# An FP32 transformer kernel: 448 bytes of space before the upper weight parts of the experts, and constant products put elsewhere

**Profile.** The page is one execution under the profiler, slowest core; times in us unless marked ns, Lnnn a source line. Parts: engine busy times, 40 slices in busy tenths (PEclk is TensorE's granted clock), DMA queues, the critical chain, the costliest instruction groups (busy, mean ns, idle before and its releaser), DMA issues. The chain is left out here.

```text
span 2103.9 us, 28949 instructions
## 1 busy us (share of the span) xinstructions
PE 1971.3 (94%) x10110; PEld 1554.5 (74%) x10110; DVE 1624.5 (77%) x1848; ACT 1229.7 (58%) x1317; POOL 272.7 (13%) x168
## 2 busy tenths in 40 slices
PE   7979899967999999999999999999999898989898
PEld 5657688745887878788887878788888576667776
DVE  6552541478999999999999999999999665644786
ACT  4434432225677777777777777777777434643551
POOL 0102044001011111110201111110111200000100
PEclk9989999988999999999999999999999999999999
DMA  6232233356999999999999999999999642001221
GB/s 210 61 99 62 67 99 100 140 204 251 315 383 379 369 389 366 388 373 381 367 388 361 385 373 380 381 370 385 371 380 366 218 101 80 21 31 61 61 65 78
DMA packets 201645, 518.45 MB, mean 246 GB/s; under 512 B 22102, under 2 KB 81662, under 8 KB 201228
## 3 DMA queue, kind: packets, MB, share of 16 engines
q1 hardware_dynamic: 191388, 482.70, 62.7%
q0 software_dynamic: 9360, 34.08, 6.2%
q10 hardware_dynamic: 832, 0.80, 0.1%
HBM read 494.43 MB, written 28.88 MB: 249 GB/s over the span
## 5 line engine op out<-in xcount | busy, mean ns | idle before, releaser
L1836 PE MATMUL bank<-moe_upper,x_hi 128*128 128x512 f32 x1536 | 628.3, 409 | 2.0 <-DVE x_hi L1988 2.0
L1838 PE MATMUL bank<-moe_upper,x_hi 128*128 128x512 f32 x1536 | 608.2, 396 | 0.0
L1911 ACT CAST moe_upper<-beyond 128x2048 fp32r<-128x2048 f32 x192 | 366.0, 1907 | 154.4 <-PE bank L1838 151.2
L1994 DVE TENSOR_TENSOR beyond_lower<-beyond,moe_upper 128x2048 fp32r<-128x2048 f32 x192 | 436.5, 2287 | 21.9 <-ACT moe_upper L1911 20.0
L1838 PEld LDWEIGHTS bank<-moe_upper,x_hi 128*128 128x128 f32 x1536 | 290.4, 189 | 70.3
L1836 PEld LDWEIGHTS bank<-moe_upper,x_hi 128*128 128x128 f32 x1536 | 288.9, 188 | 72.2 <-issue 2.2
L1837 PE MATMUL bank<-beyond_lower,x_hi 128*128 128x512 f32 x768 | 303.7, 395 | 0.0
L1911 ACT CAST moe_upper<-mixed_t 128x2048 fp32r<-128x2048 f32 x96 | 183.0, 1907 | 83.8 <-PE bank L1838 77.1
L1994 DVE TENSOR_TENSOR above_lower<-above,moe_upper 128x2048 fp32r<-128x2048 f32 x96 | 219.4, 2287 | 10.2 <-ACT moe_upper L1911 8.6
L1994 DVE TENSOR_TENSOR mixed_t_lower<-mixed_t,moe_upper 128x2048 fp32r<-128x2048 f32 x96 | 218.3, 2287 | 11.3 <-ACT moe_upper L1911 11.2
L1911 ACT CAST moe_upper<-above 128x2048 fp32r<-128x2048 f32 x96 | 183.0, 1907 | 66.2 <-PE bank L1838 66.2
(11 more groups left out here) (617 smaller groups left out, 3368.0 us busy)
## 6 DMA issues: line engine op xcount, KB each, us to landing
beyond<-in_w_exp_in_dram SPq DMA_DIRECT2D x128, 1024.0 KB, 7.4
mixed_t<-in_w_exp_in_dram SPq DMA_DIRECT2D x64, 1024.0 KB, 7.7
above<-in_w_exp_in_dram SPq DMA_DIRECT2D x64, 1024.0 KB, 7.5
beyond<-in_w_exp_out_dram SPq DMA_DIRECT2D x64, 1024.0 KB, 8.6
mixed_t<-in_w_exp_out_dram SPq DMA_DIRECT2D x32, 1024.0 KB, 6.8
above<-in_w_exp_out_dram SPq DMA_DIRECT2D x32, 1024.0 KB, 9.0
ahead<-in_w_in_dram SPq DMA_DIRECT2D x23, 512.0 KB, 5.2
ahead<-in_w_in_dram SPq DMA_DIRECT2D x3, 1536.0 KB, 7.0
```

What stands on the lines that cost most here:

```text
L1836: nc.tensor.matmul(to, hi[:, f, :], upper[u][:, t, cols], start=f == 0 and not biased, stop=False)
L1838: done = nc.tensor.matmul(to, lo[:, f, :], upper[u][:, t, cols], start=False, stop=f == NK - 1)
L1911: nc.scalar.copy(upper[h % SPLIT][:, :, :], ring[s][:, :, :]).then_inc(hi_ready, 1)
L1994: nc.vector.tensor_tensor(lower[s][:, :, :], ring[s][:, :, :], upper[h % SPLIT][:, :, :].bitcast(F32), ALU.subtract).then_inc(lo_ready, 1)
```

**Timings so far.**

- device time, median of 3 runs: 2108.65 us
- range of the runs: 2104.05 to 2108.72 us
- the profiled execution's own time: 2105.66 us
- its span: 2103.9 us
- mean granted TensorE clock: 0.974
- PE, DVE, ACT busy: 1971.3, 1624.5, 1229.7 us

**Reference program.**

```python
def first_block(x, ...):
    h = layer_norm(x, ln_in_g, ln_in_b)
    ...
        m = gated_mixer(h, ...)
        h = layer_norm(DEEPNORM_ALPHA * h + m, ln1_g[l], ln1_b[l])
        f = moe_ffn(h, w_router[l], b_router[l], w_exp_in[l], b_exp_in[l], w_exp_out[l], b_exp_out[l])
        h = layer_norm(DEEPNORM_ALPHA * h + f, ln2_g[l], ln2_b[l])
    return h
```

**Patch.** A buffer `spacing` of 448 bytes in each partition is allocated between `onehot` and what comes next in the stages of the experts and the closing stage; nothing reads or writes it. `moe_upper0` so moves from 180480 to 180928 (704 above a multiple of 2048), and `combine_up` from 189248 to 189696 (1280). Three constant products of 512 columns are added after the transposes of the stage that turns the attention's heads, constant products of 512 and 384, and of 512 and 256 columns, after the two groups of transposes in the last expert, and of the five constant products before the closing norm's transposes two are left.

```diff
--- before.py
+++ after.py
@@ -1123,6 +1123,8 @@
                 for i in range(NT):
                     last = nc.tensor.transpose(k.bank[c][:, i * P:(i + 1) * P], o[:, i, c * P:(c + 1) * P], k.ident)
                 last.then_inc(transposed, 1)
+            if values is not None:
+                keep_busy(nc, k, 7, (512,) * 3)
 
     k.heads.counted(transposed=tiles, ready=1 if heads else 0)
 
@@ -1874,6 +1876,7 @@
                 pe.wait_ge(x_lo_ready, rest * 2 + 6)
                 for half in range(2):
                     transpose_half(half, rest * 2 + 3 + half)
+                    keep_busy(nc, k, 0, (512, (384, 256)[half]))
                 pe.wait_ge(y_sb, rest * 2 + 2)
                 pe.wait_ge(a_lo_ready, rest * 2 + 4)
                 outputs(rest * PIECES + LAST, [slot(0, 0, n) for n in range(4)])
@@ -2144,7 +2147,7 @@
                     nc.tensor.matmul(to, r.onehot[:, i * P:(i + 1) * P], r.y[:, half], start=False, stop=True)\
                         .then_inc(summed, 1)
             pe.wait_ge(var_ready, t0 + 1)
-            keep_busy(nc, k, 3, (512,) * 5)
+            keep_busy(nc, k, 3, (512, 512))
             pe.wait_ge(normed, (m + 1) * NT)
             for c in range(4):
                 turn(c)
@@ -3324,6 +3327,7 @@
             r.share, r.out_bias = rsb("share", [P, NT, 3, NE]), rsb("out_bias", [96, D], F32R)
 
             (r.y, r.y_lower), r.onehot = overlaid(nc, moe, "y", [P, D]), rsb("onehot", [P, 512])
+            rsb("spacing", [P, 112])
             r.ring, r.lower = ([
                 x[:, 4 * s:4 * s + 4, :].rearrange("p (a b) t -> p a (b t)", a=2) for x in (first, second) for s in range(2)]
                 + [third[:, 2 * FF * s:2 * FF * s + 2 * FF].rearrange("p (a b) -> p a b", a=2) for s in range(LOADED - 4)]
```

**Outcome.** New time over old: 0.9861, so faster.

The changed kernel takes 2077.61 us (median of 4 runs, 2075.64 to 2079.59) against 2106.35 us for the kernel before on the same chip (2103.51 to 2108.72): a ratio of 0.9861, 95% interval 0.9848 to 0.9874. The profiled execution took 2075.64 us, its span is 2073.8 us, its mean granted clock 0.974, as before.

The account below looks back on a forecast made before the run. The prediction took TensorE to bound the expert stage, with VectorE close behind. From 2108.65 us it took 26 us for the experts' products and 4 us for the constant products: 2078 us, range 2069 to 2105.

Parts of the forecast that it names:

- The sum: Whole kernel: 2108.65 us less 26 us in the expert stage and 4 us for constant products, about 2078 us.
- The bound: Expert stage, 640 to 1000 us: TensorE bounds at clock 1.00, busy throughout, with VectorE busy 343.53 of 360 us.
- The cause: Expert products: upper parts at 256 instead of 704 past a multiple of 2048 make 0.2333 us instead of 0.2267 us.
- The one inexact step: Expert stage and values projection: every operand but the experts' upper parts was said to stand at 704.
- The size of it: Expert stage: 4608 products gain 0.0067 us each, 31 us in all.
- The wait for VectorE: Expert stage: VectorE's 343.53 us against about 350 us turns some gain into waits, so 26 us were counted.
- The constant products: Head turning, last expert and before the closing norm: added or removed constant products return 4 us together.
- In the turning of the heads: Ahead of L134: three new constant products in 5.23 us of idle keep the clock up, returning about 2 us.
- The last expert: Last expert: pairs of constant products before 1.96 us of idle may return 1 to 2 us.
- In the closing stage: Before the closing norm: three of five constant products go, 4.3 us at most, 1 us counted.
- a slower VectorE: Expert stage: equal places slow VectorE's subtractions 6%, products stay 0.2333 us, about 12 us lost, 2121 us; slower: 0.05.

**Why the prediction was right in its time, and where its steps were off.**

The main cause: in the expert stage TensorE sets the pace, and its FP32R products (the partial products of which each FP32 product is made) came every 0.2330 us while the upper weight parts stood at another offset in the partition than the tokens and the ring, and every 0.2271 us once they stood alike. 4608 products x 0.0059 us are 27 us, and with the 448 bytes alone the stage took 26.8 us less and the kernel 2082.2 us instead of 2105.43 us. With the constant products alone it took 2106.09 us, no change.

Point by point:

- The sum. It was 2108.65 less 26 and 4 us, which is 2078.65 and was put down as 2078. The 2108.65 us were the median of three runs; with a fourth it is 2106.35 us. So 30 us were forecast to go and 28.7 us went, and that the two times differ by less than 1 us is partly luck.
- The bound. The prediction took TensorE at full clock as the bound of the experts, with VectorE close behind. That held: after the change TensorE is busy 360.00 of 360 us, at a granted clock of 1.00, and VectorE 349.94 us.
- The cause. It compared the experts' 0.2333 us with 0.2267 us in the values projection and laid the difference to the place of the upper parts. That held, and it is the relative place: with 512 bytes instead of 448 the kernel took 2106.92 us, with all operands moved by the same 64 bytes 2081.06 us. Before the change, an absolute place that is slow would have fitted the two samples as well. Which operands have to agree was tried apart. With the ring, which holds the lower weight parts, 64 bytes above tokens and upper parts, the experts' products came every 0.2320 us. With the tokens' parts 64 bytes below everything else they came every 0.2289 us; in the stage that merges the two attention branches, where the tokens' parts are the moving operand, that same shift took the distance from 0.2268 to 0.2333 us. The one inexact step is that all operands stood at 704: the buffers do, but a product reads 128 columns of the tokens as its stationary operand, and these blocks start 512 bytes apart, at 704, 1216, 1728 and 192 above a multiple of 2048. In the changed kernel the products with the blocks 4 to 7 of an expert come every 0.2267 us at each of the four places (over 400 pairs for each block between 640 and 1600 us), so for the stationary operand it is enough that the offset above a multiple of 512 bytes agrees.

  Neither ScalarE nor VectorE is needed for the slow pace. In this stretch of the kernel before, both stand still, and TensorE makes its last expert products:

```profile
1662.00:1667.00 5.00, 5.00 (x23) 4.00 (x23) 0.00 (x0) 0.00 (x0) 0.00 (x0) 1.00 0.93 370
```

```profile
1662.28 0.40 PE L1836 MATMUL bank<-moe_upper,x_hi 128*128 128x512 f32 x1
...
1666.48 0.40 PE L1836 MATMUL bank<-moe_upper,x_hi 128*128 128x512 f32 x1
```

  The first fence is the busy time of the engines, the second the timeline of PE, both of the kernel before. Eighteen products take 4.20 us there, 0.2333 us each, with nothing but DMA traffic beside them. In the changed kernel the last expert products, from 1630 to 1637 us, start 0.227 us apart.
- The size of it. The 31 us for the pace came from two samples of nine products, at start times given to 0.01 us; over the whole stretch the distance fell by 0.0059 us and not by 0.0067 us, so this term is worth 27 us.
- The wait for VectorE. 5 us were taken off for new waits, since VectorE seemed to have no room. This step failed. After the change TensorE has no idle time in the stretch from 640 to 1000 us, and before the products with the upper parts it idled 0.3 us in the whole kernel; VectorE went from 95% to 97% busy and did not stop it. That 31 less 5 us comes to 26 us, near the 26.8 us by which the stage was shorter with the 448 bytes alone, is two errors that cancel.
- The constant products. 4 us were counted. Added without the 448 bytes they brought nothing that can be measured (ratio 0.9999, 0.9990 to 1.0009, so at most 2 us). On top of the 448 bytes they seem to be worth more: the changed kernel stands at 0.9861 (0.9848 to 0.9874) of the kernel before and the one with the space alone at 0.9885 (0.9867 to 0.9902), some 5 us apart with intervals that overlap a little. The traces place about half of that: 0.6 us in the turning of the heads, 0.9 us in the last expert, 1.0 us in the closing stage. The rest was not located, so the size of this term stays open.
- The same products stage by stage. In the turning of the heads, the time from the first transpose to the first product of the next projection (L134 with `band_upper`) went from 20.27 to 19.77 us, a quarter of the 2 us counted; it was 19.74 us with the constant products alone and 20.32 us with the space alone. The last expert, from its last transposes to its last product, went from 16.52 to 15.00 us, as counted; with the space alone it was 15.91 us, so 0.6 us of it came from the space. In the closing stage little or nothing was gained: from the last expert product to the first product with `combine_up` it took 27.33 us before, 26.81 us after, 27.81 us with the constant products alone, and 27.77 us with the space alone. The transposes now start 23.25 us after the last expert product instead of 24.29 us, but take 3.67 us, at half clock, instead of 1.91 us.
- The rival that would have made the kernel slower, a slower VectorE, did not come: its subtraction takes 2286 ns for 2048 columns, 2287 before.

Why the clock gave back so little in the stage that turns the heads is in the granted clock of the changed kernel, in busy time by stretch:

```profile
core 0: us, PE busy (x) PEld busy (x) DVE busy (x) ACT busy (x) POOL busy (x), PEclk, DMA share, GB/s
150.00:153.00 3.00, 1.18 (x5) 1.04 (x6) 1.08 (x2) 0.00 (x0) 0.00 (x0) 1.00 0.01 4
153.00:154.00 1.00, 1.00 (x4) 0.77 (x4) 0.00 (x0) 0.00 (x0) 0.00 (x0) 0.54 0.75 210
154.00:156.00 2.00, 2.00 (x7) 1.51 (x6) 0.00 (x0) 0.00 (x0) 0.00 (x0) 0.50 1.17 325
156.00:158.00 2.00, 2.00 (x9) 1.65 (x8) 0.00 (x0) 0.00 (x0) 0.00 (x0) 0.88 0.40 97
```

The constant products kept it at 1.00 across the idle time, and the products started at full pace at 151.82 us; then the clock fell to 0.50 all the same, from about 153.1 us to 156.5 us, after 2.66 us of idle. Before, the products started at 0.50, at 153.06 us, and it lasted to about 157.7 us. The fall was moved and shortened, not avoided. It does not always come. The kernel with all operands moved by 64 bytes has the same constant products and 2.65 us of idle behind them, and its clock stayed at 1.00:

```profile
153.00:156.00 3.00, 0.74 (x2) 0.00 (x0) 2.42 (x5) 0.34 (x1) 0.00 (x0) 1.00 0.00 0
156.00:158.00 2.00, 1.60 (x7) 1.37 (x8) 0.10 (x1) 0.00 (x0) 0.00 (x0) 1.00 0.14 32
158.00:161.00 3.00, 3.00 (x15) 2.49 (x14) 0.00 (x0) 0.00 (x0) 0.00 (x0) 1.00 1.09 322
```

There the way from the first transpose to the next projection took 18.12 us, the whole 2 us that the prediction counted. Of the six traces with these constant products it is the only one; in the other five the clock fell and the way took 19.74 to 19.95 us. No run shows what decides between the two. The Trainium skill, in "TensorE: Matmul & The Clock Gate", under "What's actually happening", has the clock gated by how busy TensorE has been recently; the trace of the changed kernel agrees in that the fall comes after an idle time, and products at work did not prevent it.

What the runs leave open is the mechanism within the memory. In the kernel before, all three distances between expert products were long: 0.2336 us from an upper to a lower part as moving operand, 0.2326 us from lower to upper, and 0.2328 us between two products that both read upper parts (medians 0.234, 0.231 and 0.232 us, over 437 to 477 pairs each). So it is not the change from one moving operand to the other alone that costs. Nor is it known why stationary operands 64 bytes below the moving ones cost 0.0018 us in the experts, and those 64 bytes above them 0.0065 us in the merge stage. For two moving operands, equality above 512 bytes without equality above 2048 was not tried, and in the experts the operands that stood apart did so by 64 bytes, or by 448 downwards; other distances were not tried.

**What to carry to other kernels.**

Where one stage is bound by TensorE, compare the start-to-start distance of equal products between stages before looking for waits: here 0.2330 against 0.2267 us, with no idle time on TensorE in the stage's middle, was 27 us in 4608 products, and it went away with 448 unused bytes. Let the buffers of all operands of such a product, moving and stationary, start at the same offset above a multiple of 2048 bytes; blocks of the stationary one may lie multiples of 512 bytes further on. Check this again after each new small buffer, since 64 bytes more took the whole gain back. Constant products that keep the clock up may return little where some idle time remains behind them (0.5 us in five traces here, 2 us in one); measure them apart from the rest, and on top of the rest as well.

**What the runs showed of the hardware that was not expected.**

- The pace of FP32R products with 512 columns at full clock depends on where their operands start relative to one another. In the experts it was 0.2271 us alike, 0.2289 us with the stationary operand 64 bytes below the moving ones, 0.2320 us with the lower parts among the moving operands 64 bytes off, 0.2330 us with the upper parts off. In the merge stage it was 0.2268 us alike and 0.2333 us with the stationary operands 64 bytes above the moving ones. All these starts are multiples of 64 bytes; the Trainium skill, in "SBUF — State Buffer", under "Operand start alignment", asks for multiples of the element size only, and calls this legality and not speed. The traces bear on speed alone: among starts that all keep that rule the pace differs by 2.6% in the experts.
- Even alike, these products do not come at 512 columns by the clock. The Trainium skill, in "TensorE: Matmul & The Clock Gate", under "Wait — 56ns, not 53.3ns?", has 215.7 ns between matmuls of 512 columns once warm; the traces here, with FP32R, have 226.7 ns at best over nine products, so the measurement decides.
- The closing stage still has its stationary `combine_up` apart from the rest (832 above a multiple of 2048 before, 1280 after), and its products come every 0.233 us before and every 0.232 us after, with both moving operands (`x_hi`, `x_lo`) alike. There two stationary operands take turns, and one of them stands apart. The merge stage with its stationary operands apart makes this the likely cause, but it was not tried in the closing stage.
